# FFN2's input of tiles 1 to 10 transposed by DMA and modulated in place, with new places for the work in each engine's order

### Which function is being tuned?

```python
def modulate(x, shift, scale):
    y = _ln_stats(x) * (1.0 + scale[:, None, :]) + shift[:, None, :]
    return y

def swiglu(h, w_gate, w_up, w_down):
    return (jax.nn.silu(h @ w_gate) * (h @ w_up)) @ w_down

mod = (jax.nn.silu(c) @ w_ada[l] + b_ada[l]).reshape(b, N_MOD, D_MODEL)
h = modulate(x, sh1, sc1)
x = layer_norm(ALPHA * x + 0.5 * g1 * swiglu(h, ffn1...), ln1_g, ln1_b)
h = modulate(x, sh2, sc2)
x = layer_norm(ALPHA * x + g2 * token_mix(h, w_in, ..., w_out), ln2_g, ln2_b)
h = modulate(x, sh3, sc3)
x = layer_norm(ALPHA * x + 0.5 * g3 * swiglu(h, ffn2...), ln3_g, ln3_b)
```

### Which lines change?

Three things are changed together.

1. The inputs of FFN2's tiles 1 to 10 ("t3") are transposed by DMA into the buffer that the TensorE transposes filled, one DMA for each block, and modulated there in place. Tile 0 keeps its TensorE transposes.
2. The down product of the last block of FFN1 reads the weights hidden chunk by hidden chunk, both halves of the output side by side, and reports after every fourth chunk; FFN2's first weight loads (n from 1 to 4), which overwrite FFN1's down weights, wait for these reports and not for the end of the whole product.
3. Most places move. Tile 2 of FFN1 is placed at 250 and not 262, and the tiles from there on 86 apart and not 87; the loads and products of the adaLN sections go from 7.2 to 8.4 apart, those of the output weights from 15 to 22; the mixer's q, k and v products follow each other directly (1.3 and 2.2 apart) where they were spread out (3.3 and 3.5 apart).

```diff
 def p0(k, q):
-    return 50 + 5.75 * k + 2.87 * q
+    return 57 + 5.1 * k + 2.55 * q
 def base(t):
-    return 262 + 87 * (t - 2)
+    return 250 + 86 * (t - 2)
 ...
 def by_dma(tag):
-    return tag[0] == "t1" and 2 <= tag[1] <= 9 or tag[0] == "t2" and tag[1] >= 1
+    return tag[0] == "t1" and 2 <= tag[1] <= 9 or tag[0] in ("t2", "t3") and tag[1] >= 1
 ...
 def mod_at(tag, kc):
     kind, t = tag
+    if kind == "t3":
+        return cbase(t) - 14 + 0.5 * kc
 ...
 def trans_dma_at(tag):
     kind, t = tag
+    if kind == "t3":
+        return cbase(t) - 34
 ...
 def ada_at(i, j):
-    return 286 + 60 * i + 7.2 * j
+    return 268 + 67.2 * i + 8.4 * j
 ...
 def fwo_at(c):
-    return ada_at(1, 0) + 6 + 15 * c
+    return ada_at(1, 0) + 10 + 22 * c
 def fw2_at(k):
-    return gate_row_at(8) + 14 + 5.2 * k
+    return gate_row_at(8) + 18 + 5 * k
 ...
+def last_down1():
+    banks = []
+    for fc in range(NFC):
+        yield dn_at(10, 2, 0) + 0.45 * fc
+        for h in range(2):
+            if fc == 0:
+                bank, before = bank_for(("dn", 10, 2, h), "f", ((EV, ("x1", 32, h)),), add_at(32, h) + 0.7)
+                banks.append(bank)
+                for s, v in due(*before):
+                    e.wait_ge(s, v)
+            ins = e.matmul(ps[banks[h]][:], lhsT=aTs[1][:, fc, 256:384], rhs=wd1[fc][:, h * 512:(h + 1) * 512],
+                           start=(fc == 0), stop=(fc == NFC - 1))
+            if fc == NFC - 1:
+                ins.then_inc(*DN.tick((10, 2, h)))
+            elif h == 1 and fc % 4 == 3 and fc < 16:
+                ins.then_inc(*WDR.tick(fc))
 ...
 # proj
     for c in range(4):
-        yield at + 3.3 * c
+        yield at + 1.3 * c
 ...
 # trans, on the SyncE queue
+    elif tag[0] == "t3":
+        free = [(GU, ("c", tag[1] - 1, 21, 1))]
     for b, (kind, gb) in enumerate(parts):
+        if b and kind == "n3":
+            yield trans_dma_at(tag) + 6 * b
         for s, v in due((AFF, (kind, gb)), *free):
             e.wait_ge(s, v)
         e.dma_start_transpose(out=hT[:, :, b * 128:(b + 1) * 128], in_=n2_of(kind, gb)).then_inc(*ev.tick((tag[0], tag[1], "all"), 16))
 ...
 # weights, on the SyncE queue
     elif n < 6:
-        yield cbase(0) - 2 + 0.1 * n
-        free = [(DN, (10, 2, 1))]
+        yield dn_at(10, 2, 0) + (1.8 * n if n < 5 else 10.5)
+        free = [(WDR, 4 * n - 1) if n < 5 else (DN, (10, 2, 1))]
```

More of the change, by code:

```diff
@@ L266, in dn_at @@
             if t == 0:
-                return 232.0
+                return 220.0
             if t == 1:
-                return 232 + 4.9 * (2 * b + h)
+                return 220 + 4.9 * (2 * b + h)
             if t < 9:
                 return base(t) + 58 + 4.8 * (2 * b + h)
-            return DN9 + 7.3 * (6 * (t - 9) + 2 * b + h)
+            return DN9 + 8 * (6 * (t - 9) + 2 * b + h)
         def gu2_at(m, fc):
@@ L310, in n1_at @@
             if t == 2:
-                return 205 + 8 * b
+                return 200 + 5 * b
             if t < 10:
-                return base(t - 1) + 14 + 5 * b
+                return base(t - 1) + 16 + 6 * b
             return base(8) + 36 + 5 * b
@@ L335, in add_at @@
             if gb < 3:
-                return 231.5 + 0.7 * (2 * gb + h)
+                return 219.5 + 0.7 * (2 * gb + h)
             if gb < 6:
-                return (238.2, 243.0, 254.8, 255.6, 258.2, 259.0)[2 * (gb - 3) + h]
+                return (226.2, 231.0, 242.8, 243.6, 246.2, 247.0)[2 * (gb - 3) + h]
             return dn_at(gb // 3, gb % 3, h) + 5.0
@@ L342, in n3_at @@
             m, b = TILE_OF[gb]
-            return cbase(m) - 39.2 + 6 * b
+            return DN9 + (53, 59, 78)[b] if m == 0 else cbase(m) - 39.2 + 6 * b
         def t1_slots(t, b):
@@ L517, in first_down @@
                 for fc in range(NFC):
-                    yield 197 + 1.6 * fc
+                    yield 185 + 1.6 * fc
                     if fc == 0:
@@ L521, in first_down @@
                             for h in range(2):
-                                bank, before = bank_for(("dn", 0, b, h), "f" if 2 * b + h < 4 else "x", ((EV, ("x1", b, h)),), 232.2 + 0.7 * (2 * b + h))
+                                bank, before = bank_for(("dn", 0, b, h), "f" if 2 * b + h < 4 else "x", ((EV, ("x1", b, h)),), 220.2 + 0.7 * (2 * b + h))
                                 banks.append(bank)
@@ L536, in down1 @@
                 aT = aTs[1] if t in (1, 10) else aTs[0]
-                for b in range(3):
+                for b in range(2 if t == 10 else 3):
                     for h in range(2):
@@ L565, in gate_row @@
                 for h in range(2):
-                    yield gate_row_at(sec) + 2.5 + 1.5 * h
-                    bank, before = bank_for(("gr", sec, h), "x", ((GRA, (sec, h)),), gate_row_at(sec) + 4.1 + 1.5 * h)
+                    yield gate_row_at(sec) + (2.5 if sec == 2 else 9) + 1.5 * h
+                    bank, before = bank_for(("gr", sec, h), "x", ((GRA, (sec, h)),), gate_row_at(sec) + (4.1 if sec == 2 else 10.6) + 1.5 * h)
                     for s, v in due((GCO, sec), *before):
@@ L576, in wmix @@
             def wmix():
-                yield 285
-                bank, before = bank_for(("wmixT",), "x", ((WMA, "T"),), 286.6)
+                yield 273
+                bank, before = bank_for(("wmixT",), "x", ((WMA, "T"),), 274.6)
                 for s, v in due((D_WMIX, "in"), *before):
@@ L585, in wmix @@
                     for h in range(2):
-                        yield fwo_at(4 + g) + 12.5 + 0.5 * h
-                        bank, before = bank_for(("wmo", g, h), "x", ((WMA, (g, h)),), fwo_at(4 + g) + 14.1 + 0.7 * h)
+                        yield fwo_at(4 + g) + 16.5 + 0.5 * h
+                        bank, before = bank_for(("wmo", g, h), "x", ((WMA, (g, h)),), fwo_at(4 + g) + 18.1 + 0.7 * h)
                         for s, v in due((WMA, "T"), (FWO, 4 + g), *before):
@@ L601, in proj @@
                     for c in range(4):
-                        yield at + 3.3 * c
-                        bank, before = bank_for(("q", m, c), "x", ((QKA, ("q", m, c)),), at + 3.3 * c + 2.0)
+                        yield at + 1.3 * c
+                        bank, before = bank_for(("q", m, c), "x", ((QKA, ("q", m, c)),), at + 1.3 * c + 1.9)
                         for s, v in due(*ready, *before):
@@ L608, in proj @@
                         ins.then_inc(*PJ.tick(("q", m, c)))
-                yield at + 13.2
-                bank, before = bank_for(("k", m), "x", ((KP, m),), at + 15.6)
+                yield at + 5.2
+                bank, before = bank_for(("k", m), "x", ((KP, m),), at + 7.5)
                 for s, v in due(*ready, *before):
@@ L616, in proj @@
                 for b, gb in enumerate(blocks):
-                    yield at + (13.3 if m < 0 else 16.5 + 3.5 * b)
-                    b1, before1 = bank_for(("v", gb, 0), "x", ((VA, gb),), at + 19.4 + 3.5 * b)
-                    b2, before2 = bank_for(("v", gb, 1), "x", ((VD, gb),), at + 19.6 + 3.5 * b)
+                    yield at + (5.3 if m < 0 else 6.5 + 2.2 * b)
+                    b1, before1 = bank_for(("v", gb, 0), "x", ((VA, gb),), at + 9.3 + 2.2 * b)
+                    b2, before2 = bank_for(("v", gb, 1), "x", ((VD, gb),), at + 9.4 + 2.2 * b)
                     for s, v in due(*before1, *before2):
@@ L714, in pe_program @@
             interleave([transposes(t) for t in PE_TAGS] + [first_pair(), first_down(), down1(1)] +
-                       [s for t in range(2, 9) for s in (one_tile(t), down1(t))] + [last_pair(), down1(9), down1(10)] +
+                       [s for t in range(2, 9) for s in (one_tile(t), down1(t))] + [last_pair(), down1(9), down1(10), last_down1()] +
                        [gate_row(2), gate_row(5), gate_row(8), wmix()] + [proj(m) for m in range(-1, NT2)] +
@@ L731, in setup @@
                 e.activation(out=csr0, in_=csr0, func=AF.Silu).then_inc(*CSR.tick(0))
-                yield 274
+                yield 262
                 for s, v in due((D_CSR1, "in")):
@@ L756, in norm @@
                 elif kind == "n2":
-                    before += [(TR, (("t3", TILE_OF[gb][0] - 2), 3))]
+                    before += [transposed(("t3", TILE_OF[gb][0] - 2))]
                 elif kind == "n3":
@@ L760, in norm @@
                     before += [(D_HM, ("t2", m + 1, "all"))] if m + 1 < NT2 else [(D_HM, ("t2", m, "all"))]
-                    before += [(TR, (("t3", m - 1), 3))] if m else []
+                    before += [transposed(("t3", m - 1))] if m else []
                 for s, v in due(*before):
@@ L826, in wmix @@
             def wmix():
-                yield 286
+                yield 274
                 for s, v in due((WM, "T")):
@@ L832, in wmix @@
                     for h in range(2):
-                        yield fwo_at(4 + g) + 13.5 + 0.7 * h
+                        yield fwo_at(4 + g) + 17.5 + 0.7 * h
                         for s, v in due((WM, (g, 1))):
@@ L919, in dma_transposed @@
```

(34 more changed lines are left out.)

36 lines of the change are left out of this document (18 added, 18 removed).

### What does the profiler show before the change?

How to read it: one execution, slowest core, us unless ns; L and a number is a source line. 1 busy time by engine, 2 the same in 40 slices (tenths; PEclk the granted TensorE clock), 3 DMA queues, 4 the chain that set the end, 5 groups by cost and what they waited for, 6 DMA issues and landing times.

```text
span 2368.3 us, 39933 instructions; the slowest of 8 cores (2350.2 to 2368.3 us)
## 1 busy us (share of the span) xinstructions
PE 2235.9 (94%) x13408; PEld 1243.4 (53%) x13408; DVE 1409.0 (59%) x2935; ACT 750.9 (32%) x1554; POOL 363.8 (15%) x312
## 2 busy tenths in 40 slices
PE   1898989899999999998899999999999999999998
PEld 1564545455555556644455555555555555555555
DVE  5555544745545542376667576757585857575645
ACT  2421211312212222344233334333333333433221
POOL 0001220201210110012103030303030303020210
PEclk9999999999999999999999999999999999999999
DMA  9975899888557322242837474647464646464657
GB/s 312 299 214 154 188 160 196 218 153 190 148 137 224 129 68 81 86 133 63 269 127 229 159 223 162 227 148 238 145 238 136 241 135 242 139 240 141 242 187 232
DMA packets 179080, 429.28 MB, mean 181 GB/s; under 512 B 83264, under 2 KB 105536, under 8 KB 157376
## 3 DMA queue, kind: packets, MB, share of 16 engines
q1 hardware_dynamic: 143888, 410.82, 55.3%
q0 software_dynamic: 33696, 14.62, 5.1%
q10 hardware_dynamic: 1296, 1.29, 0.2%
HBM read 385.33 MB, written 56.10 MB: 186 GB/s over the span
## 4 chain that ended last, share of the span: by engine, by line
PE 76%; DVE 6%; DMA 6%; issue 5%; SPq 2%; POOL 2%; ACT 2%; DVEq 0%; POOLq 0%; ACTq 0%
PE ps L504 23%; PE ps L695 21%; PE ps L711 9%; PE ps L548 8%; PE ps L624 3%; PE ps L607 2%; PE ps L679 2%; PE ps L681 2%; POOL t_arena L1273 2%; PE ps L530 1%; DMA t_arena<-scr_x 1%; DVE t_arena L979 1%; DVE t_stt L954 1%; PE ps L642 1%; DMA t_arena<-w_out_l 1%
## 5 line engine op out<-in xcount | busy, mean ns | idle before, releaser
L504 PE MATMUL ps<-t_arena 128*128 128x384 bf16 x3872 | 644.8, 330 | 26.4 <-ACT t_arena L783 19.2
L695 PE MATMUL ps<-t_arena 128*128 128x384 bf16 (+1 forms) x3872 | 630.5, 322 | 20.6 <-DVE t_arena L1191 9.4
L504 PEld LDWEIGHTS ps<-t_arena 128*128 128x128 bf16 x3872 | 381.8, 99 | 284.7 <-issue 39.5
L695 PEld LDWEIGHTS ps<-t_arena 128*128 128x128 bf16 x3872 | 375.7, 98 | 261.4 <-issue 36.5
L1266 POOL TENSOR_TENSOR t_stt<-t_stt,t_mhalf 128x1 f32<-128x1 f32 x195 | 117.7, 604 | 1641.9 <-DVE t_stt L962 1584.5
L711 PE MATMUL ps<-t_arena 128*128 128x512 bf16 x1408 | 321.6, 379 | 1.0 <-DMA t_arena<-scr_d 1.0
L548 PE MATMUL ps<-t_arena 128*128 128x512 bf16 x1320 | 291.9, 381 | 3.3 <-DVE t_arena L1071 3.3
L1071 DVE TENSOR_TENSOR t_arena<-ps,t_sg 128x384 bf16<-128x384 f32 x242 | 133.5, 556 | 251.7 <-PE ps L504 218.9
L954 DVE BATCH_NORM_STATS2 t_stt<-t_arena 128x6 f32<-128x512 f32 x386 | 251.5, 683 | 30.3 <-DMA t_arena<-x_c 27.0
L1273 POOL TENSOR_TENSOR t_arena<-t_arena 128x1024 f32<-128x1024 f32 x95 | 228.4, 2404 | 265.7 <-DVE t_arena L979 265.7
L772 ACT ACTIVATE t_arena<-t_arena,t_stt 128x1024 f32<-128x1024 f32 x95 | 118.1, 1244 | 372.1 <-DVE t_stt L966 372.1
(11 more groups left out here) (93 smaller groups left out, 1527.6 us busy)
## 6 DMA issues: line engine op xcount, KB each, us to landing
t_arena<-scr_gu SPq DMA_DIRECT2D x121, 1024.0 KB, 8.2
t_arena<-scr_d SPq DMA_DIRECT2D x44, 1024.0 KB, 6.1
t_arena<-w_ada_t SPq DMA_DIRECT2D x72, 512.0 KB, 10.0
t_arena<-x_c SPq DMA_DIRECT2D x66, 512.0 KB, 6.7
t_arena<-scr_x SPq DMA_DIRECT2D x65, 512.0 KB, 7.0
t_arena<-ffn_w_gu SPq DMA_DIRECT2D x44, 512.0 KB, 11.7
t_arena<-ffn_w_down SPq DMA_DIRECT2D x44, 512.0 KB, 7.0
scr_x<-t_arena SPq DMA_DIRECT2D x33, 512.0 KB, 3.2
```

Source lines behind the costliest of these rows:

```text
L504: ins = e.matmul(ps[bank][:, 0:384], lhsT=wgu[j][:, kc, g, fc % 2 * 128:(fc % 2 + 1) * 128], rhs=hT[:, kc, :], start=(kc == 0), stop=(kc = ...
L695: ins = e.matmul(ps[bank][:, 0:T], lhsT=wv[:, kc, g, fc % 2 * 128:(fc % 2 + 1) * 128], rhs=hTc[:, kc, 0:T], start=(kc == 0), stop=(kc == 7))
```

### What were the times without the change?

| what | before |
|---|---|
| time, median of 3 runs (lowest to highest) | 2368.0 us (2366.81 to 2493.16) |
| the profiled execution's own time | 2369.84 us |
| its span, slowest of 8 cores | 2368.3 us |
| spans of all cores | 2350.2 to 2368.3 us |
| PE (TensorE matmul) busy | 2235.9 us, 94% |
| DVE (VectorE) busy | 1409.0 us, 59% |
| ACT (ScalarE) busy | 750.9 us, 32% |
| POOL (GpSimd) busy | 363.8 us, 15% |
| PE on the chain that ended last | 76% |
| mean DMA rate | 181 GB/s |

### What was expected?

The prediction took TensorE to bound the kernel almost everywhere (busy 94% of the span, 76% of the chain of waits). Its terms 13 + 14 + 8 = 35 us gave 2333 us, range 2312 to 2362.

### What happened to the run time?

The edit saved 1.6% of the run time.

The kernel after takes 2329.31 us (median of 4 runs, 2327.97 to 2535.45) against 2368.33 us (median of 4, 2366.81 to 2493.16): a ratio of 0.9835, 95% interval 0.9813 to 0.9858, so 39 us or 1.65% faster. In some executions the cores of one die are granted a lower clock and take longer, whatever the kernel, and neither such executions (here those of 2535.45 and 2493.16 us) nor such cores are compared in this document. The span of its slowest core, core 0, is 2328.9 us; before it was core 3 with 2368.3 us.

A forecast was written before the change was run, and what follows sets the result against it.

The forecast's parts named there:

- 13 us of transposes: FFN2's tiles: TensorE transposes replaced by DMAs free 1.4 us of TensorE a tile, 13 us over ten tiles.
- 14 us of idle time beside FFN1's tiles: Beside FFN1's tiles: spacing out DMA issues and output and adaLN weight loads returns most of TensorE's idle time, about 14 us.
- 8 us at the start of FFN2: Where FFN2 begins, 19.7 of 118 us idle: weights loaded earlier and later mixer places should give 8 us.
- the modulated tile would be ready in time: FFN2's tiles: DMAs land in 6.1 us; gate and up products begin 17 us after the first of the old transposes.
- The mixer's q, k and v products run together: Mixer: q, k and v products in one run may cost a microsecond where banks come free late; counted as nothing net.
- The feared loss: SyncE queue: late transposing DMAs delay weights and gate products some 6 us in ten tiles; 2393 us or more, over 2% slower 0.06.

### Why was the prediction nearly right in its sum and wrong in its terms?

I forecast 2333 us from three terms, 13 us of transposes, 14 us of idle time beside FFN1's tiles and 8 us at the start of FFN2. The kernel took 2329.3 us, 0.9835 of the 2368.3 us before (0.9813 to 0.9858). That the sum was right within 4 us is largely luck: the two terms that make up 21 of the 35 us brought about 2 us between them, and two effects that had no term, 9 to 12 us each, took their place.

The copies spoken of below are the kernels before and after with a plain DMA in place of every transposing one (the transposition is left out); each was compared with the copy of after.

- **Main cause: the order of the work in FFN1.** From the first pair of tiles to FFN1's tile 7 the kernel after is 32 us faster (196.2 + 459.4 against 184.7 + 438.7 us). Putting FFN1's old places back alone cost 21 of the 28 us that separate the two copies (2328.2 us for that of after, 2349.3 with the old places, 2356.2 for that of before), or, by the median of cores 0 to 3 over more executions, 26 of 32 us (2316.6, 2342.6 and 2348.7 us). The rest of the gain lies in FFN2, where tiles 1 to 10 took 7.2 us less.
- **The transposes taken off TensorE, 13 us predicted: nothing.** The step "TensorE bounds, so 1.34 us less work in each of ten tiles is 13 us" failed. With the transposes put back on TensorE the copy took 2322.5 to 2324.3 us, no more than with the DMAs (2324.5 and 2331.8 us). The 2.2 us saved in two tiles became 2.7 us of waiting, 2.0 of it for the attention probabilities that VectorE normalizes: TensorE came to them before they were ready. That the modulated tile would be ready in time was right; it was another input that was not.
- **The mixer's q, k and v products run together, nothing predicted: 9 us.** Spreading them out again took 1047.3 us for FFN2's tiles 1 to 10 against 1037.7 us (1044.8 against 1036.2 us with TensorE transposes). I had weighed only waits for PSUM banks and set them at nothing; instead the scores no longer wait for the copy of the keys, which had cost 1.9 us in two tiles. These 9 us less some 2 us that the DMAs cost are the 7.2 us by which that stretch became shorter, which the traces alone would have let one put down to the transposes.
- **The spacing of the side work (adaLN, output weights), 14 us predicted: right in kind, 17 to 21 us in size.** Between FFN1's tiles 2 and 7 the time fell by 20.7 us. The old spacing put back alone made this stretch 21.6 us longer in the traced execution of the copy, with TensorE waiting 9.6 us for VectorE before the output-weight products, and the copy 17 us longer over five executions. The size was off since I counted idle time alone: in tiles 2 to 5 idle time fell by 11.9 us, and TensorE's busy time by 8.5 us for nearly the same matmuls, because the granted clock was 1.00 instead of 0.96 to 0.98. The Trainium skill, in "TensorE: Matmul & The Clock Gate", section "What's actually happening", describes a clock gated between 1.2 and 2.4 GHz by recent activity; the traces agree in so far as the lower level came in or right behind waits of 3.3 to 6.8 us.
- **The first pair of tiles, not in the sum: 11.5 us.** The prediction gave the moved places of the pair no term and no reason for that. With only these places old again, and the rest in step, the pair took 9.6 us longer in the copy: TensorE waited 4.6 us instead of 0.9 us for the first down products, and from 180 us to tile 2 its mean granted clock was 0.94 against 1.00.
- **The start of FFN2, 8 us predicted: 2.4 us.** TensorE's 6.3 us wait for FFN2's first weights went away, but waits for copies and modulations took its place. The failed step was to read a wait that ends last as time to be won, with others close behind it. Splitting the last down product, so that the loads could start early, earned nothing either: with it in one piece again the stretch took 368.7 us against 368.6, and the wait stayed away, for the other new places alone let the loads be issued 5.7 us before FFN2's first gate product (in the copy of before, 3.4 us behind it).
- **The feared loss, 2393 us by late transposing DMAs, did not come.** FFN2's gate products did not wait for them: they landed after 4.4 us in the median there, 9.7 us at most.

Open: the copies show 28 to 32 us of the 39 to 41 us. In the traces the missing part, 7.8 us, lies between tiles 2 and 7, where the kernel before took 13.7 us and that after 5.9 us more with real transposing DMAs than with plain ones. These sizes rest on single executions. By time, on one chip, the kernel before lost 9 to 11 us by its transposing DMAs; for the kernel after a loss is not shown, since copies with its order differ by up to 6 us in this stretch. Which of issue and landing does it was not tried.

### What carries over to other kernels?

Work taken off the busiest engine is worth only what its next input allows: before counting the work as won, look at what the engine would wait for if it came there 1 us earlier. In a kernel whose engines run a fixed order, set the places by the pace that the trace shows and space side work by how fast its loads really land; here that was worth most of the gain. When several places move at once, undo them one at a time, since a stretch that becomes shorter by the expected amount can have done so for another reason.

### What did the runs show of the hardware that I had not expected?

- A transposing DMA holds the SyncE queue longer than a plain one of the same bytes: at least 1.22 us an issue against 0.59 us over the run, 1.68 against 0.69 us in the median beside FFN1's tiles 2 to 5. There, with the DMA share at 0.7 to 0.95, it landed after 13.0 us in the median against 6.1 us (the kernel before, core 3, and its copy with plain DMAs, core 0; on core 0 of both, 11.9 against 6.1 us). In FFN2's tiles the medians were 4.4 and 4.3 us (after and its copy) and 7.2 and 6.6 us (before and its copy), core 0 each. The Trainium skill says in "Advanced Engine Details and Errata", under "X-Bar Transpose (TRN2)", that transpose DMAs are as fast as regular ones. FFN2's stretch agrees in landing; the full queues and the issue times do not, and the measurement decides.
- The clock cost nearly as much as the stalls (8.5 us beside 11.9 us in four tiles of FFN1). It also fell in two of FFN2's tiles of after (at 1474.0 and 1832.4 us), each time when TensorE had just waited 2.0 us for VectorE. Two tiles after one another, core 0, and the stretch at half the clock in the second, windows view; the second has 1.0 us more idle and 1.4 us more busy time, for as many matmuls:

```profile
1341.30:1460.00 118.70, 116.27 (x699) 63.15 (x705) 83.45 (x185) 45.39 (x107) 21.89 (x19) 1.00 0.65 200
1460.00:1581.10 121.10, 117.65 (x699) 63.81 (x705) 83.00 (x181) 45.61 (x107) 21.23 (x18) 0.99 0.63 196
...
1474.00:1477.40 3.40, 3.40 (x13) 1.60 (x11) 3.21 (x5) 0.49 (x1) 1.53 (x1) 0.50 0.94 245
```
